# Six of eight output tiles of a sliding attention turned and gated inside its own stage, two within the projection

## The chip, the core and the metric

The kernel runs on one core of one Trainium2 chip. Its engines are TensorE (PE, the matrix engine; PEld is its weight loads), VectorE (DVE), ScalarE (ACT), GpSimd (POOL) and SyncE (SP, which issues the loads of weights). The metric is the device time of one execution in microseconds (us); less is better. The inputs are float32, and the result is compared with a float32 reference.

## What is computed

Two transformer blocks over 512 tokens of width 1024. The change concerns the second layer of the first block, of which this is the core (16 heads of width 64 in 8 pairs, a window of 128 tokens):

```python
def odd_layer(h, w_in, b_in, sinks, w_out):
    proj = h @ w_in + b_in
    q, k, v, g = jnp.split(proj, ODD_SPLITS, axis=-1)
    ...
    o = sliding_window_attention(q, k, v, sinks, alibi_slopes(SW_HEADS))
    return (o * jax.nn.silu(g)) @ w_out
```

The output o is [512 tokens, 1024]. The projection by w_out contracts over the 1024 columns, so o has to be turned: eight row tiles of 128 columns, each four 128x128 transposes. Each turned tile is multiplied by silu(g), and then split.

## The kernel before

Every large product is made in three matmuls (`product`, L230 to L232): each float32 operand is split into a high part, which is the operand rounded to the type fp32r, and the rest, its low part. A weight unit of 128x1024 comes by DMA from SP (`stream`), ACT copies its high part (`cut_high`, L213), and DVE or POOL subtracts it from the whole to give the low part (`cut_low`, L218). There are 3 raw and 2 cut buffers. An operand from the kernel itself is split in the same way.

The program is a list of stages. All stages of one call of `run` stand in one block, in which each engine works through its own list in order and waits only on semaphores. Between two blocks stands a barrier of all engines (L239, L250). One of these barriers lies between the sliding attention and the projection of its output.

**The sliding attention** (`attend_pairs`, tag "sw") has 32 units: 8 pairs of heads by 4 tiles of 128 tokens. It is a pipeline over 35 steps. In step s PE makes the scores of unit s (L1015), then a part of the filler, then the values of unit s-3 (L1032) and the transposes of the probabilities of unit s-2 (L1042), then more filler. DVE adds the mask and finds the maximum (L1139), ACT makes the exponentials (L1079 for the sink, L1082) and copies the turned probabilities out of PSUM (L1068, L1072), and DVE scales the values by the reciprocal of the sum (L1113, L1114, L1124) into `o_tok`. Out of order nothing can pass: PE writes the values of a unit only when DVE has taken those of the unit before.

**The filler** of this stage (`fill_c`) is the last part of the input projection: the eight 128-row tiles of the gate g, each of eight products, 64 turns in all. Turns are dealt over 34 of the steps, so that nearly every step has two. They alternate between PSUM banks 6 and 7. DVE adds the bias to each finished tile and writes it to `gT` (L572). The weight units of the filler are cut by ACT and POOL. `fill_c.starts` says at which turns ACT and DVE have a part in it: every eighth.

**After the barrier** comes `Turn` with a gate, then `Combine` ("out_c"). Turn makes all 32 transposes of `o_tok` into the eight PSUM banks (L671). ACT makes silu of the eight tiles of `gT` in place (L677), then copies the high parts (L685) to `h_hi`. DVE multiplies each turned tile by its gate (L696), and POOL subtracts to give the low parts `h_lo` (L707). Combine makes 8 x 8 products, k outermost: the first product of k = 0 in bank b waits until the turned tile there has been gated (`wait_bank`), and the first product of a k waits until the low part of tile k is there (`out_lo`). Then DVE adds the result to `x`, and a norm follows.

## Time and profile before

| | us |
|---|---|
| three runs | 1633.97, 1627.95, 1633.12 (median 1633.12) |
| the profiled execution | 1628.3 |
| its span in the trace | 1626.5 |
| sliding attention, about | 576.7 to 674.6 of the span |
| from its last value matmul to the first product of out_c | 674.62 to 683.51 |

The 1.8 us between the execution and its span lie outside the trace. All times in the rows below are us from the span's start. A row of the timeline has start, duration, engine, line, operation and tiles; xN merges N neighbours, and the duration then runs from the start of the first to the end of the last; the bracket is the idle time of the engine before it and who ended it.

### The profile page before, as it was taken

The numbers are of one execution on the slowest core, as the hardware profiler recorded it, in microseconds if no ns is written. First come the engines' busy times: TensorE is split into PE (matmuls) and PEld (weight loads), VectorE is DVE, ScalarE is ACT, GpSimd is POOL, SyncE is SP. The second block draws the span as 40 slices with busy tenths as digits, with TensorE's granted clock in tenths as the row PEclk, the third lists the DMA queues.
The fourth block names the chain that finished last, engine by engine and source line by source line (L and its number), as shares of the span: only waits on it lengthen the run. The fifth ranks groups of instructions, "written<-read, shape, count | busy, mean of one in ns | idle before, by whom it ended". The sixth has DMA issues, their size and how long they took to land. (4 is left out here: it accounts for less than half of the span.)

```text
span 1626.5 us, 20633 instructions
## 1 busy us (share of the span) xinstructions
PE 1551.9 (95%) x7858; PEld 1268.9 (78%) x7858; DVE 806.1 (50%) x1611; ACT 663.3 (41%) x1369; POOL 224.5 (14%) x138
## 2 busy tenths in 40 slices
PE   7999999989899999989999999989998999999997
PEld 6888777777787889877878877768766888888886
DVE  3222288757734565446534476746555333333224
ACT  4222355565423366634235643553245322322112
POOL 0000022155300011310012233222100000000000
PEclk9999999999999999999999999989998999999999
DMA  5322211111322431123421221113220232223232
GB/s 209 98 97 96 89 61 53 40 53 52 113 95 68 147 91 40 40 78 119 143 78 65 91 66 65 42 51 104 91 65 26 93 102 93 102 92 103 91 104 78
DMA packets 39778, 137.60 MB, mean 85 GB/s; under 512 B 4929, under 2 KB 5313, under 8 KB 39553
## 3 DMA queue, kind: packets, MB, share of 16 engines
q1 hardware_dynamic: 33984, 123.75, 23.0%
q10 hardware_dynamic: 5696, 12.55, 2.5%
q8 instruction: 63, 1.03, 0.3%
q14 instruction: 35, 0.28, 0.1%
HBM read 128.02 MB, written 2.10 MB: 80 GB/s over the span
## 5 line engine op out<-in xcount | busy, mean ns | idle before, releaser
L213 ACT ACTIVATE cut_hi<-raw 128x1024 fp32r<-128x1024 f32 x228 | 241.8, 1060 | 605.9 <-PE ps L230 596.9
L230 PE MATMUL ps<-h_hi,cut_hi 128*128 128x512 f32 (+1 forms) x1120 | 450.5, 402 | 10.9 <-DVE arena L1230 6.1
L218 DVE TENSOR_TENSOR cut_lo<-raw,cut_hi 128x1024 fp32r<-128x1024 f32 x172 | 212.9, 1238 | 467.4 <-ACT cut_hi L213 465.6
L232 PE MATMUL ps<-h_hi,cut_lo 128*128 128x512 f32 (+1 forms) x1120 | 436.8, 390 | 0.0
L231 PE MATMUL ps<-h_lo,cut_hi 128*128 128x512 f32 (+1 forms) x1120 | 436.8, 390 | 0.0
L230 PEld LDWEIGHTS ps<-h_hi,cut_hi 128*128 128x128 f32 x1120 | 211.8, 189 | 75.3 <-issue 23.2
L232 PEld LDWEIGHTS ps<-h_hi,cut_lo 128*128 128x128 f32 x1120 | 211.6, 189 | 45.2
L231 PEld LDWEIGHTS ps<-h_lo,cut_hi 128*128 128x128 f32 x1120 | 212.0, 189 | 37.4
L218 POOL TENSOR_TENSOR cut_lo<-raw,cut_hi 128x1024 fp32r<-128x1024 f32 x56 | 133.7, 2388 | 684.2 <-ACT cut_hi L213 684.2
L230 PE MATMUL ps<-cut_hi,h_hi 128*128 128x512 f32 (+1 forms) x368 | 143.4, 390 | 9.4 <-DVE cut_lo L218 7.2
L232 PE MATMUL ps<-cut_hi,h_lo 128*128 128x512 f32 (+1 forms) x368 | 142.3, 387 | 0.0
L231 PE MATMUL ps<-cut_lo,h_hi 128*128 128x512 f32 (+1 forms) x368 | 142.0, 386 | 0.0
L230 PEld LDWEIGHTS ps<-cut_hi,h_hi 128*128 128x128 f32 x368 | 69.6, 189 | 25.5 <-issue 6.3
L1032 PEld LDWEIGHTS ps<-arena,scr 128*128 128x128 f32 x528 | 70.7, 193 | 15.0 <-ACT scr L1068 6.2
L232 PEld LDWEIGHTS ps<-cut_hi,h_lo 128*128 128x128 f32 x368 | 69.4, 189 | 14.1
L231 PEld LDWEIGHTS ps<-cut_lo,h_hi 128*128 128x128 f32 x368 | 69.6, 189 | 13.5
L1032 PE MATMUL ps<-arena,scr 128*128 128x64 f32 x528 | 71.8, 273 | 3.9 <-ACT scr L1068 2.1
L230 PE MATMUL ps<-cut_hi,ff_hi 128*128 128x512 f32 x176 | 68.5, 389 | 1.4 <-DVE cut_lo L218 1.4
L231 PE MATMUL ps<-cut_lo,ff_hi 128*128 128x512 f32 x176 | 68.5, 389 | 0.0
L232 PE MATMUL ps<-cut_hi,ff_lo 128*128 128x512 f32 x176 | 68.5, 389 | 0.0
L1082 ACT ACTIVATE scr<-scr,small 128x256 f32<-128x256 f32 (+3 forms) x112 | 56.8, 508 | 0.0
L1889 POOL TENSOR_TENSOR small<-small 128x1 f32<-128x1 f32 x4 | 2.2, 548 | 364.6 <-DVE small L1901 364.6
(324 smaller groups left out, 2055.0 us busy)
## 6 DMA issues: line engine op xcount, KB each, us to landing
raw<-weights SPq DMA_DIRECT2D x228, 512.0 KB, 3.3
scr<-scr ACTq DMA_DIRECT2D x34, 64.0 KB, 3.6
x<-x_in SPq DMA_DIRECT2D x4, 512.0 KB, 6.1
x<-x_in ACTq DMA_DIRECT2D x1, 2048.0 KB, 8.4
q_stack<-qT_lo ACTq DMA_DIRECT2D x16, 128.0 KB, 2.3
out<-x SPq DMA_DIRECT2D x4, 512.0 KB, 2.6
consts<-tables ACTq DMA_DIRECT2D x1, 1732.0 KB, 7.9
big_row<-big_in ACTq DMA_DIRECT2D x2, 512.0 KB, 6.7
```

Source lines behind the costliest of these rows:

```text
L213: act.activation(cut_hi[:, u % CUT, :], raw[:, u % RAW, :], ACT.Copy).then_inc(hi_ready, 1)
L218: eng.tensor_tensor(cut_lo[:, u % CUT, :], raw[:, u % RAW, :], cut_hi[:, u % CUT, :].bitcast(F32), ALU.subtract).then_inc(lo_ready, 1)
L230: a = pe.matmul(out, left[0], right[0], start=start, stop=False)
L231: pe.matmul(out, left[0], right[1], start=False, stop=False)
L232: return a, pe.matmul(out, left[1], right[0], start=False, stop=stop)
L1032: last = pe.matmul(ps[:, 5, m * 64:m * 64 + 64], pT(m)[:, b * P:(b + 1) * P], u["v"][b][m], start=b == 0, stop=b == nb - 1)
L1082: last = act.activation(prob(i, m), score(i, m) if whole else prob(i, m), ACT.Exp, bias=stat(NMAX, i, m), scale=1.0 if whole else -1.0, ac ...
L1889: pool.tensor_tensor(rs[:, 32 + t:33 + t], ms[:, 32 + t:33 + t], neg_half[:, 0:1], ALU.pow)\
```

## The change

Of the eight row tiles of `o_tok`, the first six are turned, gated and split inside the attention's stage, behind the filler's turns (`GatesAndTurns` takes the place of `fill_c` as filler and drives it). Tile k is turned at turn 20 + 8k, four steps or more after its units have been written, into the one of banks 6 and 7 that is free between two gate tiles. The product that next starts in that bank waits for DVE's gating of the tile. The other two tiles are turned in the first round of the projection (`LastTurns`, `OutC`), after its fourth product; banks 6 and 7 are used there, and the products that start in them wait until both tiles are gated.

The gate is no longer silu by ACT's function. It is tanh(g/2) by ACT into a scratch tile `tanh_c`, then (tanh + 1) * g by DVE (`gate_scale`, both inputs in SBUF), then the product with the turned tile times 0.5 (`gate_pair`). `yc_hi` lies where the low parts of the queries lay (so it waits for `queries_c`), `yc_lo` where the gate lay. In the stage POOL makes six low parts between its cuts of weights. For 13 positions (7 tanh, 6 high parts) ACT has a new operation in the stage, and for 13 (7 scalings, 6 gatings) DVE.

```diff
--- before.py
+++ after.py
@@ -279,7 +279,7 @@
             old_sems.clear()
         class Part:
-            cuts = 0
+            cuts = made = 0
...
@@ -622,8 +622,8 @@
                         self.before.wait_bank(pe, b)
                     starts = k not in ws
                     if starts:
-                        if self.before and k < self.before.nk:
-                            pe.wait_ge(self.before.out_lo, k + 1)
+                        if self.before and self.before.made <= k < self.before.nk:
+                            pe.wait_ge(self.before.out_lo, k + 1 - self.before.made)
                         ws[k] = unit(pe, self.u0 + k)
                     a, z = product(pe, ps[:, b, :], [v[:, t * P:(t + 1) * P] for v in self.y(k)],
                                    [v[:, half * 512:(half + 1) * 512] for v in ws[k]], k == 0, k == self.nk - 1)
@@ -632,9 +632,12 @@
                     if k == self.nk - 1:
                         z.then_inc(self.done, 1)
-            def dve(self, dve):
+            def before_sums(self, dve):
                 for k in range(1, self.nk):
                     cut_low(dve, self.u0 + k)
+            def dve(self, dve):
+                self.before_sums(dve)
                 if self.x_back:
                     dve.wait_ge(x_loaded, self.x_back)
                 for t in range(NT):
@@ -1858,14 +1861,161 @@
                                   out=o_tok[:, t, h * 64:(h + 2) * 64],
                                   sink=[row("sinks")[:, h + m:h + m + 1] for m in range(2)],
                                   neg_sink=[neg_sink[:, h + m:h + m + 1] for m in range(2)]))
-        fill_c.span = len(units) + 2
+        yc_hi, yc_lo = at("yc_hi", [P, 8, S], F32R, ARENA), at("yc_lo", [P, 8, S], F32R, ARENA + 5632)
+        tanh_c = part(16384, [2, S])
+        tc_act_out, tc_dve_out, tc_turned = (sem("tc_" + m) for m in ("act_out", "dve_out", "turned"))
+        def turn_pair(pe, k, turned):
+            for t in range(NT):
+                last = pe.transpose(ps[:, 6 + (k + 1) % 2, t * P:(t + 1) * P], o_tok[:, t, k * P:(k + 1) * P], ident)
+            last.then_inc(turned, 1)
+        def gate_tanh(act, j, tanh):
+            act.activation(tanh_c[:, j % 2, :], gT[:, j, :], ACT.Tanh, scale=0.5).then_inc(tanh, 1)
+        def gate_scale(dve, j, scaled):
+            dve.scalar_tensor_tensor(gT[:, j, :], tanh_c[:, j % 2, :], 1.0, gT[:, j, :], ALU.add, ALU.mult)\
+               .then_inc(scaled, 1)
+        def gate_pair(dve, k, gated):
+            dve.scalar_tensor_tensor(gT[:, k, :], ps[:, 6 + (k + 1) % 2, :], 0.5, gT[:, k, :], ALU.mult, ALU.mult)\
+               .then_inc(gated, 1)
+        class GatesAndTurns(Part):
+            n = cuts = fill_c.n
+            u0, pe_turns, span = fill_c.u0, fill_c.pe_turns, len(units) + 2
+            early = 6
+            plan = {8 * f: "unit" for f in range(8)}
+            plan.update({8 * j + 10: f"tanh {j}" for j in range(7)})
+            plan.update({8 * j + 12: f"scale {j}" for j in range(7)})
+            plan.update({8 * k + 21: f"gate {k}" for k in range(early)})
+            plan.update({8 * k + 23: f"high {k}" for k in range(early)})
+            steps = sorted(plan)
+            starts = tuple(steps)
+            def count(self, what):
+                kinds = ("tanh", "high") if what.startswith(("tanh", "high")) else ("scale", "gate")
+                return [self.plan[f] for f in self.steps if self.plan[f].startswith(kinds)].index(what) + 1
+            def pe(self, pe):
+                gate_turns = fill_c.pe(pe)
+                for f in range(self.pe_turns):
+                    k = (f - 20) // 8
+                    if f % 8 == 4 and 0 <= k < self.early:
+                        pe.wait_ge(sliding.outputs[0], 4 * k + 4)
+                        pe.wait_ge(fill_c.out_dve, k + 2)
+                        turn_pair(pe, k, tc_turned)
+                    if f % 8 == 0 and 3 <= f // 8 < 3 + self.early:
+                        pe.wait_ge(tc_dve_out, self.count(f"gate {f // 8 - 3}"))
+                    next(gate_turns)
+                    yield
+            def act(self, act):
+                gates = fill_c.act(act)
+                for f in self.steps:
+                    what, _, i = self.plan[f].partition(" ")
+                    if what == "unit":
+                        next(gates)
+                    elif what == "tanh":
+                        act.wait_ge(fill_c.out_dve, int(i) + 1)
+                        if int(i) >= 2:
+                            act.wait_ge(tc_dve_out, self.count(f"scale {int(i) - 2}"))
+                        gate_tanh(act, int(i), tc_act_out)
+                    elif what == "high":
+                        act.wait_ge(tc_dve_out, self.count("gate " + i))
+                        act.wait_ge(queries_c, 32 * (int(i) + 1))
+                        act.activation(yc_hi[:, int(i), :], gT[:, int(i), :], ACT.Copy).then_inc(tc_act_out, 1)
+                    yield
+                for _ in gates:
+                    pass
+            def dve(self, dve):
+                gates = fill_c.dve(dve)
+                for f in self.steps:
+                    what, _, i = self.plan[f].partition(" ")
+                    if what == "unit":
+                        next(gates)
+                    elif what == "scale":
+                        dve.wait_ge(tc_act_out, self.count("tanh " + i))
+                        gate_scale(dve, int(i), tc_dve_out)
+                    elif what == "gate":
+                        dve.wait_ge(tc_turned, int(i) + 1)
+                        dve.wait_ge(tc_dve_out, self.count("scale " + i))
+                        gate_pair(dve, int(i), tc_dve_out)
+                    yield
+                for _ in gates:
+                    pass
+            def low(self, pool, k):
+                pool.wait_ge(tc_act_out, self.count(f"high {k}"))
+                pool.tensor_tensor(yc_lo[:, k, :], gT[:, k, :], yc_hi[:, k, :].bitcast(F32), ALU.subtract)
+            def pool(self, pool):
+                for f in range(1, self.n + 1):
+                    if f >= 4:
+                        self.low(pool, f - 4)
+                    cut_low(pool, self.u0 + f)
+                for k in range(self.n - 3, self.early):
+                    self.low(pool, k)
+        sliding = attend_pairs("sw", units, 2 * P, fill=GatesAndTurns(), rest=stacks)
         run(Setup(), norm_a, first_projection, Lambda(), Emptied(first_projection), first_attention, gates, DtAndScale(), TokenMajor(), Chunks(), out_a, norm_c,
             in_c, KeyCopies(),
-            Emptied(in_c, 8), attend_pairs("sw", units, 2 * P, fill=fill_c, rest=stacks))
+            Emptied(in_c, 8), sliding)
         recycle()
-        turn_c = Turn("oc", lambda t, k: o_tok[:, t, k * P:(k + 1) * P], lambda k: (h_hi[:, k, :], h_lo[:, k, :]), 8,
-                      gate=lambda k: gT[:, k, :])
-        out_c = Combine("out_c", "out_c", lambda k: (h_hi[:, k, :], h_lo[:, k, :]), 8, before=turn_c)
+        oc_act_out, oc_turned, oc_gated, oc_lo = (
+            sem("oc_" + m) for m in ("act_out", "turned", "gated", "lo"))
+        class LastTurns(Part):
+            made, nk, out_lo = 6, 8, oc_lo
+            def wait_bank(self, pe, b):
+                if b == 4:
+                    for k in (6, 7):
+                        turn_pair(pe, k, oc_turned)
+                if b >= 6:
+                    pe.wait_ge(oc_gated, 3 if b == 6 else 2)
+            def pool(self, pool):
+                for k in (6, 7):
+                    pool.wait_ge(oc_act_out, k - 4)
+                    pool.tensor_tensor(yc_lo[:, k, :], gT[:, k, :], yc_hi[:, k, :].bitcast(F32), ALU.subtract)\
+                        .then_inc(oc_lo, 1)
+        class OutC(Combine):
+            def act(self, act):
+                gate_tanh(act, 7, oc_act_out)
+                cut_high(act, self.u0 + 1)
+                for k in (6, 7):
+                    act.wait_ge(oc_gated, k - 4)
+                    act.activation(yc_hi[:, k, :], gT[:, k, :], ACT.Copy).then_inc(oc_act_out, 1)
+                for k in range(2, self.nk):
+                    cut_high(act, self.u0 + k)
+            def before_sums(self, dve):
+                dve.wait_ge(oc_act_out, 1)
+                gate_scale(dve, 7, oc_gated)
+                cut_low(dve, self.u0 + 1)
+                for k in (6, 7):
+                    dve.wait_ge(oc_turned, k - 5)
+                    if k == 7:
+                        dve.wait_ge(oc_gated, 1)
+                    gate_pair(dve, k, oc_gated)
+                for k in range(2, self.nk):
+                    cut_low(dve, self.u0 + k)
+        last_turns = LastTurns()
+        out_c = OutC("out_c", "out_c", lambda k: (yc_hi[:, k, :], yc_lo[:, k, :]), 8, before=last_turns)
         class RowNorm(Part):
...
-        run(turn_c, out_c, norm_m, Mixer())
+        run(last_turns, out_c, norm_m, Mixer())
```

Order on PE in the attention's stage, at the first of the six places (scores, filler, values, transposes of one step). Before:

```order
L1015 MATMUL ps<-k_his,q_stack 128x256 [waits queries_c,sw_maxed]
L1015 MATMUL ps<-k_los,q_stack 128x256
L1015 MATMUL ps<-k_his,q_stack 128x256
L1015 MATMUL ps<-k_los,q_stack 128x256
L230 MATMUL ps<-h_hi,cut_hi 128x512
L231 MATMUL ps<-h_lo,cut_hi 128x512
L232 MATMUL ps<-h_hi,cut_lo 128x512
L1032 MATMUL ps<-arena,scr 128x64 [waits sw_out,sw_pT_out]
L1032 MATMUL ps<-arena,scr 128x64
L1042 MATMUL ps<-consts,scr 128x128 [waits sw_pT_out,sw_expd]
L1042 MATMUL ps<-consts,scr 128x128 x3
```

After (L1018, L1035 and L1045 are L1015, L1032 and L1042 of before):

```order
L1018 MATMUL ps<-k_his,q_stack 128x256 [waits queries_c,sw_maxed]
L1018 MATMUL ps<-k_los,q_stack 128x256
L1018 MATMUL ps<-k_his,q_stack 128x256
L1018 MATMUL ps<-k_los,q_stack 128x256
L1870 MATMUL ps<-consts,arena 128x128 [waits in_c2_out_dve,sw_out]
L1870 MATMUL ps<-consts,arena 128x128 x3
L230 MATMUL ps<-h_hi,cut_hi 128x512
L231 MATMUL ps<-h_lo,cut_hi 128x512
L232 MATMUL ps<-h_hi,cut_lo 128x512
L1035 MATMUL ps<-arena,scr 128x64 [waits sw_out,sw_pT_out]
L1035 MATMUL ps<-arena,scr 128x64
L1045 MATMUL ps<-consts,scr 128x128 [waits sw_pT_out,sw_expd]
```

Four transposes (L1870) now stand ahead of the filler's product, with a wait for the attention's output and for the gate tile of the bank.

Order on PE around the barrier. Before:

```order
L1032 MATMUL ps<-arena,scr 128x64 [waits sw_out,sw_pT_out]
L1032 MATMUL ps<-arena,scr 128x64 x3
L239 UNCONDITIONAL_BRANCH
L250 UNCONDITIONAL_BRANCH [waits barrier_Pool_Activation_PE_DVE_SP_release]
L671 MATMUL ps<-consts,arena 128x128 x32
L230 MATMUL ps<-cut_hi,h_hi 128x512 [waits lo_ready,oc_out_lo,oc_gated]
L231 MATMUL ps<-cut_lo,h_hi 128x512
L232 MATMUL ps<-cut_hi,h_lo 128x512
L230 MATMUL ps<-cut_hi,h_hi 128x512 [waits oc_gated]
```

After:

```order
L1035 MATMUL ps<-arena,scr 128x64 x3
L239 UNCONDITIONAL_BRANCH
L250 UNCONDITIONAL_BRANCH [waits barrier_Pool_Activation_PE_DVE_SP_release]
L230 MATMUL ps<-cut_hi,yc_hi 128x512 [waits lo_ready]
...
L232 MATMUL ps<-cut_hi,yc_lo 128x512
L1870 MATMUL ps<-consts,arena 128x128 x8
L230 MATMUL ps<-cut_hi,yc_hi 128x512
...
L232 MATMUL ps<-cut_hi,yc_lo 128x512
L230 MATMUL ps<-cut_hi,yc_hi 128x512 [waits oc_gated]
```

The 32 transposes are gone from behind the barrier; the first product waits for the weights alone, eight transposes come after the twelfth matmul, and the wait for the gated tiles is at the seventh bank.

Order on ACT around the barrier. Before:

```order
L1068 ACTIVATE scr<-ps 128x512 [waits sw_valued,sw_turned] x2
L239 UNCONDITIONAL_BRANCH
L256 UNCONDITIONAL_BRANCH [waits barrier_Pool_Activation_PE_DVE_SP_release]
L677 ACT_TABLE_LOAD
L677 ACTIVATE arena<-arena 128x512 x8
L685 ACTIVATE h_hi<-arena 128x512 [waits oc_gated] x8
L213 ACTIVATE cut_hi<-raw 128x1024 [waits raw_loaded1]
```

After (L1071 is L1068 of before, L1934 the high part of tile 5, L1874 the tanh of tile 7, L2001 the high parts of tiles 6 and 7):

```order
L1071 ACTIVATE scr<-ps 128x512 [waits sw_valued,sw_turned]
L1934 ACTIVATE yc_hi<-arena 128x512 [waits queries_c,tc_dve_out]
L1071 ACTIVATE scr<-ps 128x512 [waits sw_valued,sw_turned]
L239 UNCONDITIONAL_BRANCH
L256 UNCONDITIONAL_BRANCH [waits barrier_Pool_Activation_PE_DVE_SP_release]
L1874 ACTIVATE arena<-arena 128x512
L213 ACTIVATE cut_hi<-raw 128x1024 [waits raw_loaded1]
L2001 ACTIVATE yc_hi<-arena 128x512 [waits oc_gated] x2
```

The table load and seven of eight gate operations no longer stand ahead of the cut of the second weight unit. No table load stands anywhere in the stage now, and of the later ones one less (that of L2273).

## Rows read from the trace of the kernel before

**Rows 1.** The page: busy time of each engine, share of the span, instructions.

```profile
PE 1551.9 (95%) x7858; PEld 1268.9 (78%) x7858; DVE 806.1 (50%) x1611; ACT 663.3 (41%) x1369; POOL 224.5 (14%) x138
```

**Rows 2.** Busy time by stretch: stretch, length, PE, PEld, DVE, ACT, POOL, clock, DMA.

```profile
576.00:676.00 100.00, 97.24 (x663) 87.31 (x662) 57.98 (x237) 68.66 (x244) 19.10 (x8) 1.00 0.17 53
...
676.34:679.75 3.41, 3.41 (x18) 3.41 (x17) 1.75 (x3) 3.40 (x6) 0.00 (x0) 0.50 0.00 0
```

**Rows 3.** Waits, 576 to 676: who for whom, total us, times, longest.

```profile
DVE scr L1139 <- PE ps L1015: 25.8, 27, 1.3
ACT scr L1068 <- PE ps L1042: 20.0, 20, 2.1
DVE arena L1124 <- PE ps L1032: 11.8, 13, 2.1
...
PEld ps L1032 <- issue: 1.7, 1, 1.7
```

**Rows 4.** Timeline of PE within the attention's stage.

```profile
658.11 0.61 PE L1042 MATMUL ps<-consts,scr 128*128 128x128 f32 x4
658.47 0.47 PE L230 MATMUL ps<-h_hi,cut_hi 128*128 128x512 f32 x1
658.78 0.39 PE L231 MATMUL ps<-h_lo,cut_hi 128*128 128x512 f32 x1
659.01 0.39 PE L232 MATMUL ps<-h_hi,cut_lo 128*128 128x512 f32 x1
...
659.72 0.40 PE L230 MATMUL ps<-h_hi,cut_hi 128*128 128x512 f32 x1
659.96 0.40 PE L231 MATMUL ps<-h_lo,cut_hi 128*128 128x512 f32 x1
```

**Rows 5.** Timeline of all engines around the barrier.

```profile
673.52 1.10 PE L1032 MATMUL ps<-arena,scr 128*128 128x64 f32 x8
...
674.94 0.74 DVE L572 TENSOR_SCALAR arena<-ps,cols 128x512 f32<-128x512 f32 x1
675.97 1.28 ACT L677 ACT_TABLE_LOAD   x1 [2.51 <-PEq L239]
...
676.01 5.35 PE L671 MATMUL ps<-consts,arena 128*128 128x128 f32 x32 [1.39 <-PEq L239]
677.26 4.27 ACT L677 ACTIVATE arena<-arena 128x512 f32<-128x512 f32 x8
678.00 4.88 DVE L696 SCALAR_TENSOR_TENSOR arena<-ps,arena 128x512 f32<-128x512 f32 x8 [2.33 <-ACT arena L677]
681.44 4.26 ACT L685 ACTIVATE h_hi<-arena 128x512 fp32r<-128x512 f32 x8
682.13 12.00 POOL L707 TENSOR_TENSOR h_lo<-arena,h_hi 128x512 fp32r<-128x512 f32 x8 [14.87 <-ACT h_hi L685]
...
683.51 0.47 PE L230 MATMUL ps<-cut_hi,h_hi 128*128 128x512 f32 x1 [2.15 <-DVE arena L696]
```

**Rows 6.** Timeline in a later stage: products at the low clock; a table load.

```profile
838.12 0.63 PE L231 MATMUL ps<-h_lo,cut_hi 128*128 128x512 f32 x1
838.54 0.63 PE L232 MATMUL ps<-h_hi,cut_lo 128*128 128x512 f32 x1
...
839.26 1.28 ACT L2273 ACT_TABLE_LOAD   x1
```

**Rows 7.** Line L1113 (min/median/max ns), and timelines of POOL and DVE.

```profile
L1113 DVE TENSOR_TENSOR small<-small x32: 148/156/1837, 586.4 to 672.7; 128x2 f32<-128x2 f32 x32
...
639.88 2.38 POOL L218 TENSOR_TENSOR cut_lo<-raw,cut_hi 128x1024 fp32r<-128x1024 f32 x1 [10.63 <-ACT cut_hi L213]
...
640.44 1.84 DVE L1113 TENSOR_TENSOR small<-small 128x2 f32<-128x2 f32 x1
...
690.65 2.34 DVE L218 TENSOR_TENSOR cut_lo<-raw,cut_hi 128x1024 fp32r<-128x1024 f32 x1 [2.40 <-ACT cut_hi L213]
696.09 1.23 DVE L218 TENSOR_TENSOR cut_lo<-raw,cut_hi 128x1024 fp32r<-128x1024 f32 x1 [3.10 <-ACT cut_hi L213]
```

More of the change, by code:

```diff
@@ L2870, in dve @@
                                           ff[0][:, j - 1, :].bitcast(F32), ALU.subtract).then_inc(self.lo, 1)
-        class GatedUnits:
+        class GatedUnits(Part):
             nk, out_lo = NFF, FeedForward.lo
```

## The prediction

> **What bounds the kernel now.** I read the page first: PE is busy for 95% of the span, every other engine for about half or less [rows 1]. So only PE's idle time and PE's work count. Then the stage: from 576 to 676 PE is busy 97.24 of 100 us at the full clock, and of what is left 1.39 is the barrier [rows 2, 5]. Among the waits of that stretch the long ones are DVE and ACT waiting for PE: 25.8 us for scores, 20.0 us in 20 waits for turned probabilities, 11.8 us for values; the longest wait of PE's own side is 1.7 us, once, at the start [rows 3]. The stage is bound by PE's issue. A busy PE need not be PE at its peak, so I looked at the spacing: operations follow each other without a hole [rows 4].
>
> Around the barrier it is different. The last value matmuls end at 674.62 (673.52 + 1.10). PE resumes at 676.01, turns 32 blocks in 5.35 us, and stands idle for another 2.15 us to 683.51 [rows 5]. What it waits for there is a chain on other engines: ACT's table load, eight silus until about 681.4, the first high part, and POOL's first low part from 682.13, 1.5 us long on average (12.00 / 8). The reader is to see 683.51 - 674.62 = 8.89 us in which no product runs.
>
> **What goes.** All 8.89 us are replaced. Behind the barrier the first product needs only weights, which POOL cuts within the stage, and high and low parts of tile 0, made some twenty steps earlier.
>
> **What stays or comes in their place.**
> 1. The barrier's gap. It hangs on DVE, which scales the last values and then adds the last bias until 675.68 (674.94 + 0.74) [rows 5]. Nothing of that changes: 1.39 us. The new work ahead of the barrier (gating and high part of tile 5, POOL's 1.5 us for its low part) comes at turns 61 and 63, one to two steps ahead of the last values, where ACT has its longest waits of 2.1 us [rows 3]; cost 0, and if that cover is gone, at most POOL's 1.5.
> 2. Eight transposes on PE in the first round. Four take 0.36 from the first start to the next product's start, and that product's second matmul follows after 0.31 in place of 0.24 [rows 4]. The 32 behind the barrier average 0.167, part of them at half clock [rows 5]. So eight cost between 0.8 and 1.3; I take 0.9, nearest to the row at full clock.
> 3. The clock. In before the granted clock is at the lower level (0.50, that is 1.2 GHz) from 676.34 to 679.75, 3.41 us, after PE had run small value matmuls and then been idle for 1.39 us [rows 2, 5]. There it slowed only transposes, which had 2.15 us of cover behind them. Now products stand in that place. At the low level two matmuls of a product start 0.42 apart (838.12, 838.54) in place of 0.23 (658.78, 659.01) [rows 4, 6], so 3.41 us do the work of 3.41 x 0.23 / 0.42 = 1.87, a loss of 1.5 to 1.6 with the rounding of the spacings; I take 1.6. It may also not fall: 0 to 1.6.
> 4. The wait at banks 6 and 7. From the barrier ACT needs 0.6 for the tanh of tile 7 and 1.05 for the cut, DVE 0.7 for the scaling and 1.23 for its cut, until about 3.0 us. The transposes end at 4 x 0.69 + 0.9 = 3.7 us (a product is three matmuls 0.23 apart) (full clock), the two gatings of 0.61 (4.88 / 8 [rows 5]) at 5.0, and PE reaches the seventh bank at 3.7 + 2 x 0.69 = 5.1. At the low clock PE is later still. Cost 0; the upper bound is what DVE would add if its cut took 2.34 instead of 1.23 [rows 7], 1.1.
> The last two tiles' low parts are needed at k = 6, over 30 us later: 0. The sum behind the last values: 1.39 + 0.9 + 1.6 = 3.9, a gain of 8.89 - 3.9 = 5.0 us.
>
> **What is added to the stage.** PE gets six times four transposes, and PE is the bound there. Each group costs 0.36 + 0.07 = 0.43 by [rows 4], 0.67 by the mean behind the barrier; I take 0.45, in all 2.7 us (2.6 to 4.0). Below, 0 would need holes in PE's issue that the rows don't show.
> ACT gets 13 operations of 0.6 us, DVE 13 of 0.61 to 0.7, POOL 6 of 1.5: 8, 9 and 9 us in 100. They hide behind PE: ACT's filler stands ahead of its wait for turned probabilities, which is 1.0 us on average (20.0 / 20 [rows 3]) and takes up 0.6. At no step do the weight cut and a tanh or high part meet (turns 0, 2 and 7 of every 8). DVE has up to 1.3 us of two new operations in one step; it waits for scores 0.96 us on average (25.8 / 27), and again for values. Of the queues that the filler drives, the weights' is the one to look at: from the fourth unit on POOL makes a low part ahead of each cut. That cut can't start before ACT's high part of the unit, by when the low part is done, and PE wants the unit eight turns on. SP's loads wait for these cuts and keep their time. 0.
>
> ACT's table loads: the one at L677 lies in the 8.89 already; that at L2273 (1.28 us [rows 6]) stood beside products of PE: 0, at best -1.3.
>
> **Sum.** 2.7 - 5.0 = -2.3 us: the profiled execution would go from 1628.3 to 1626.0. The executions shown lie at 1628 and at 1633 to 1634, with no profile of the upper pair. The median is 1633.12; the mean of the three and the profiled one is 1630.8. Since I can't say on which side a new median falls, I set the change against 1630.8: 1628.5.
>
> **A rule beside the trace.** [Rows 7] show DVE's addition of two columns taking 1.84 us instead of 0.156 while POOL cuts weights (640.44, inside 639.88 to 642.26), and a cut of DVE's at 2.34 beside POOL against 1.23 alone; in the stage PE did not stop for it. The Trainium skill, GPSIMD Engine Reference, section 1 (Specifications), states that POOL shares its SBUF interfaces with VectorE and contends with its instructions that have two SBUF inputs. By that rule, and the trace agrees, the change is worse than its counts: seven scalings are of that kind, and six more POOL operations can hold DVE's additions. It is the mechanism of the slower rival.
>
> **Rivals.**
> - **The clock holds** (25%). The fall came after a mix of small matmuls and idle time; products right behind the barrier are denser than transposes. Then term 3 is 0: -3.9, 1626.9.
> - **The transposes in the stage are free** (7%). For it: PE's loads are busy 87 of 100, not 97 [rows 2]. Against: the spacing. -5.0 to -6.6, 1625.8 to 1624.2.
> - **DVE becomes late in the stage** (10% in some measure, 5% in full). PE may write values only when DVE has taken the last ones. If POOL's six low parts and the seven scalings collide, each scaling costs 0.7 + 0.55 (half of 2.34 - 1.23) and each gating 0.61, and with no slack left all reach PE: 7 x 1.25 + 6 x 0.61 = 12.4. It decides from the point at which DVE's additional work in a step exceeds its waits of about 1 us for scores plus 0.9 for values (11.8 / 13 [rows 3]). Then 12.4 + 2.7 - 5.0 = +10.1: 1640.9. Against: an addition held for 1.84 us now costs PE nothing.
> - **The gain is used up by another wait** (13%): at banks 6 and 7, or with the barrier held by POOL, 1.1 + 1.5 on top of term 3, and the transposes at 0.67 a group: 1.3 + 2.6 - 2.3 = +1.6, 1632.4.
> - **The tanh does not do what it says**: if it needed another table than the exponentials, two loads of 1.28 for each of seven would come into the stage, 18 us on ACT and up to +15.7. The order of the changed kernel has no table load in the stage, so under 1%. The Trainium skill, ScalarE: Activation LUTs, section "Table sets: the hidden batching unit", lists tanh in the set of exp; the rows of this trace do not show it.
>
> **Chances.** The forecast has 45%. Range: from the lower executions less 3.9 to 5.0 (1623 to 1624) to the upper ones unchanged (1634): 1623.5 to 1634. About 0.5% (8.2 us) is what a measurement of this kernel can tell from no change. No likely case is that large by itself; with the spread of 6 us between executions, the faster cases may show as over 0.5%: 14%. Slower by over 0.5%: 5%, the third rival in full. Within: 81%.
>
> **What would show it.** In the profile after: 24 transposes of the new line within the stage and PE still without holes there, the stage 2.7 us longer; ACT's waits for turned probabilities down by up to 8 us in total; one gap of about 1.4 at the barrier and then products at once; eight transposes behind the fourth product and no wait at the seventh; the low clock over the first products, matmuls 0.42 apart. It is wrong if PE waits for DVE (L1124 of before) or ACT (L1068) inside the stage, if the gap at the barrier grows over 2 us, or if the stage grows by less than 1.5 us.

## The result, and the profile after

| | median of | us | lowest to highest |
|---|---|---|---|
| before | 9 | 1631.12 | 1627.12 to 1635.56 |
| after | 9 | 1625.32 | 1623.25 to 1625.82 |

The ratio is 0.9953, 95% interval 0.9936 to 0.9971. The median fell by 5.8 us; the prediction had 2.3. The profiled execution took 1623.25 us, its span 1621.6.

The page of after, busy time of each engine:

```profile
PE 1547.7 (95%) x7858; PEld 1265.0 (78%) x7858; DVE 808.4 (50%) x1619; ACT 660.6 (41%) x1367; POOL 222.7 (14%) x138
```

Against [rows 1] PE has the same 7858 instructions and is busy for 4.2 us less. The work is the same, so some of it ran faster. That is the first sign of a clock.

The waits of after in its attention stage, 578 to 679 (who for whom, total us, times, longest):

```profile
DVE scr L1142 <- PE ps L1018: 22.8, 27, 1.3
ACT scr L1071 <- PE ps L1045: 18.1, 18, 1.6
DVE arena L1127 <- PE ps L1035: 7.9, 9, 2.1
...
PEld ps L1035 <- issue: 1.7, 1, 1.7
...
PE ps L1035 <- DVE arena L1127: 1.3, 1, 1.3
```

The three long waits of [rows 3] (25.8, 20.0, 11.8) have shrunk to 22.8, 18.1, 7.9: DVE and ACT took the new work out of their waits for PE. The single wait of PE for DVE, 1.3 us some ten us into the stage, is there in before too. In the stage's middle PE looks like this (start, duration, engine, line, operation):

```profile
608.75 0.29 PE L1018 MATMUL ps<-k_los,q_stack 128*128 128x256 f32 x1
608.88 0.60 PE L1870 MATMUL ps<-consts,arena 128*128 128x128 f32 x4
609.23 0.48 PE L230 MATMUL ps<-h_hi,cut_hi 128*128 128x512 f32 x1
609.55 0.39 PE L231 MATMUL ps<-h_lo,cut_hi 128*128 128x512 f32 x1
```

From the four transposes' start to the product's is 0.35, and the product's second matmul follows after 0.32 instead of 0.23: the form of [rows 4]. No hole opened.

Around the barrier, timeline of after (the bracket is idle time before, and who ended it):

```profile
677.59 1.10 PE L1035 MATMUL ps<-arena,scr 128*128 128x64 f32 x8
...
679.01 0.74 DVE L572 TENSOR_SCALAR arena<-ps,cols 128x512 f32<-128x512 f32 x1
...
680.09 0.47 PE L230 MATMUL ps<-cut_hi,yc_hi 128*128 128x512 f32 x1 [1.39 <-PEq L239]
...
681.56 0.63 PE L232 MATMUL ps<-cut_hi,yc_lo 128*128 128x512 f32 x1
...
681.99 0.63 PE L230 MATMUL ps<-cut_hi,yc_hi 128*128 128x512 f32 x1
...
684.49 1.03 PE L1870 MATMUL ps<-consts,arena 128*128 128x128 f32 x8
685.13 1.29 DVE L1881 SCALAR_TENSOR_TENSOR arena<-ps,arena 128x512 f32<-128x512 f32 x2 [2.23 <-PE ps L1870]
...
685.28 0.47 PE L230 MATMUL ps<-cut_hi,yc_hi 128*128 128x512 f32 x1
...
686.75 0.40 PE L230 MATMUL ps<-cut_hi,yc_hi 128*128 128x512 f32 x1
```

The line whose additions POOL holds up, in after (min, median, max ns), and one of POOL's new low parts:

```profile
L1116 DVE TENSOR_TENSOR small<-small x32: 148/155/1833, 587.9 to 676.8; 128x2 f32<-128x2 f32 x32
```

```profile
675.48 1.26 POOL L1958 TENSOR_TENSOR yc_lo<-arena,yc_hi 128x512 fp32r<-128x512 f32 x1 [4.56 <-ACT yc_hi L1934]
```

The addition is held as long as in before (1833 against 1837 ns, [rows 7]). Back to PE: the last values end at 678.69 and the first product starts 1.39 later, not 8.89 [rows 5]. Eight transposes take 0.79 to the next product's start. The seventh bank (686.75) has no bracket: no wait. Matmuls run at the low clock, 0.43 apart (681.56, 681.99), over these 3.41 us. The window, with its granted clock third from the end:

```profile
681.00:684.41 3.41, 3.41 (x10) 2.58 (x9) 1.65 (x2) 0.64 (x1) 0.00 (x0) 0.50 0.00 0
```

The same pieces of the program in the two traces, read from the starts of the same matmuls ("end" of the eighth product is the start of its last matmul):

| us | before | after | change |
|---|---|---|---|
| start of the span to the first score | 576.77 | 578.32 | +1.55 |
| first score to start of the last value group | 97.57 | 100.10 | +2.53 |
| from there to the end of the eighth product of k = 0 | 14.49 | 9.48 | -5.01 |
| the other products and the norm's start | 49.04 | 49.18 | +0.14 |
| the rest of the program to PE's last matmul | 881.16 | 876.89 | -4.27 |
| PE's last to the end of the span | 7.47 | 7.63 | +0.16 |

The two rows that the change touches give -2.5, where -2.3 was forecast. But not one instruction differs up to the first score, and in the rest only a table load is gone; still these two rows move by +1.55 and -4.27. The rest of each, by the windows of before and of after:

```profile
737.88:1619.03 881.15, 850.40 (x4265) 694.35 (x4266) 410.51 (x775) 322.68 (x567) 95.08 (x56) 0.98 0.26 84
```

```profile
737.08:1613.97 876.89, 843.07 (x4265) 688.30 (x4266) 410.47 (x775) 321.33 (x566) 95.07 (x56) 0.99 0.26 85
```

The same 4265 matmuls, DVE and POOL alike to 0.04 us, and PE busy for 7.3 us less at a mean clock of 0.99 against 0.98. The low stretches themselves, first of before, then of after:

```profile
737.88:741.15 3.27, 3.27 (x8) 2.59 (x9) 3.27 (x6) 3.27 (x7) 0.00 (x0) 0.50 0.49 160
836.73:840.14 3.41, 3.41 (x11) 2.93 (x11) 0.00 (x0) 2.30 (x5) 0.00 (x0) 0.50 0.46 154
1085.90:1096.14 10.24, 5.91 (x29) 5.44 (x28) 8.98 (x21) 4.60 (x10) 1.37 (x2) 0.50 0.00 1
1150.76:1154.17 3.41, 3.41 (x10) 2.63 (x8) 3.38 (x6) 2.11 (x3) 0.00 (x0) 0.50 0.36 135
1232.68:1242.92 10.24, 8.07 (x29) 6.04 (x29) 3.26 (x6) 2.85 (x4) 0.00 (x0) 0.50 0.01 2
```

```profile
732.20:735.61 3.41, 3.40 (x17) 3.00 (x16) 2.19 (x5) 2.11 (x4) 0.55 (x1) 0.50 0.00 0
834.60:838.01 3.41, 3.41 (x11) 2.73 (x11) 0.00 (x0) 2.85 (x8) 0.00 (x0) 0.50 0.49 154
1083.77:1090.60 6.83, 2.92 (x14) 2.95 (x15) 5.88 (x14) 2.30 (x4) 1.37 (x2) 0.50 0.00 0
```

In the rest before has 30.6 us at the low level and after 10.2; the first stretch of after lies just ahead of the rest, in the row of +0.14.

Followed matmul by matmul, after gains 1.30 of its 4.27 us at before's stretch from 737.88, 0.5 at the one from 1085.90, nothing at the one from 1150.76 (what the products lose there a later wait gives back), and 2.15 at the one from 1232.68; 0.4 comes between 831 and 834, without a low clock. So some 3.9 of the 4.27 us lie in the stretches. So the question for the experiments: is that a gift of this pair of executions, or does it belong to the kernels?

### The profile page after: what moved, and what is told of

Its sections match the earlier page's. It is cut to its first block and busy times, and to the rows that moved or that the text cites. A ratio compares the mean times of both kernels' runs of the same rounds, so it can differ in the third digit from the quotient of the medians.

```text
span 1621.6 us, 20651 instructions
## 1 busy us (share of the span) xinstructions
PE 1547.7 (95%) x7858; PEld 1265.0 (78%) x7858; DVE 808.4 (50%) x1619; ACT 660.6 (41%) x1367; POOL 222.7 (14%) x138
## 5 line engine op out<-in xcount | busy, mean ns | idle before, releaser
L230 PE MATMUL ps<-cut_hi,h_hi 128*128 128x512 f32 (+1 forms) x304 | 117.5, 387 | 7.5 <-DVE cut_lo L218 7.5
L232 PE MATMUL ps<-cut_hi,h_lo 128*128 128x512 f32 (+1 forms) x304 | 116.6, 384 | 0.0
L231 PE MATMUL ps<-cut_lo,h_hi 128*128 128x512 f32 (+1 forms) x304 | 116.6, 384 | 0.0
L1035 PEld LDWEIGHTS ps<-arena,scr 128*128 128x128 f32 x528 | 69.9, 191 | 14.7 <-ACT scr L1071 6.0
L1035 PE MATMUL ps<-arena,scr 128*128 128x64 f32 x528 | 70.9, 271 | 3.9 <-ACT scr L1071 2.1
L230 PEld LDWEIGHTS ps<-cut_hi,h_hi 128*128 128x128 f32 x304 | 57.1, 188 | 20.2 <-issue 6.1
L232 PEld LDWEIGHTS ps<-cut_hi,h_lo 128*128 128x128 f32 x304 | 57.1, 188 | 11.4
L231 PEld LDWEIGHTS ps<-cut_lo,h_hi 128*128 128x128 f32 x304 | 57.1, 188 | 11.1
```

Source lines behind the costliest of these rows:

```text
L230: a = pe.matmul(out, left[0], right[0], start=start, stop=False)
L231: pe.matmul(out, left[0], right[1], start=False, stop=False)
L232: return a, pe.matmul(out, left[1], right[0], start=False, stop=stop)
L1035: last = pe.matmul(ps[:, 5, m * 64:m * 64 + 64], pT(m)[:, b * P:(b + 1) * P], u["v"][b][m], start=b == 0, stop=b == nb - 1)
```

## Experiments

Below, "low-clock time" of an execution is worked out from its mean granted clock: (1 - clock) x 2 x span, since a stretch at 0.50 lacks half. "Local" is the time from the first score to the end of the eighth product of k = 0: 112.07 in before, 109.58 in after. Means, with their standard errors, are used where executions are compared, because they spread over 6 to 16 us. All executions of before taken beside these kernels (85) have a mean of 1632.3 (1632.2 with the 12 of its repeat), those of after (21, with the repeat) 1623.8 ± 0.5.

### 1. Both kernels again

Both kernels as they are, each against before.

> The kernel before, unchanged, as a control. Theory L (the change itself gives 2.5 us at the attention and its projection, and the rest of the measured difference is low-clock stretches of TensorE elsewhere, which differ from execution to execution): ratio 1.000 within 0.003, executions spread over 1627 to 1636 us, and a profile in which the distance from the last product of out_c to the end of the program differs by 1 to 5 us from that of the first profile of the same kernel (881.2 us from the first product of the next stage), with other low-clock stretches. Theory R (the rest of the program is itself faster in the changed kernel): that distance is again 881.2 within 0.5 us.

> The changed kernel, unchanged, as a control in the same session. Theory L: 1623 to 1626 us again, ratio near 0.996, and from the first score of the attention to the end of the first eight products again 109.6 us (112.1 in before); the distance from the first product of the next stage to the end is no longer 876.9 but moves with the low-clock stretches. Theory R: that distance is again 876.9 within 0.5 us.

Measured: before 1630.71 (12 executions, ratio 0.9999, 0.9977 to 1.0020), after 1623.62 (12, ratio 0.9939, 0.9918 to 0.9961). The gain is real and larger than 2.3. Local repeated to 0.02 us: 112.05 and 109.59, the latter again with the low clock behind the barrier. The rest of the program did not repeat: 888.33 in this trace of before (37.6 us low), 879.43 in this one of after (27.3 low). One kernel's rest differs from itself by 7.2 us and the other's by 2.5.

### 2. The last bias ahead of the last scaling

```diff
                             next(beside, None)
+                        if tag == "sw" and step == n + LAG - 1:
+                            for _ in filler:
+                                pass
                     for _ in filler or ():
```

The changed kernel; DVE now adds the last bias before it scales the last values, so that it reaches the barrier earlier.

> The changed kernel, with DVE's last bias of the filler (0.74 us) ahead of the scaling of the last values instead of behind it. The barrier's gap on TensorE hangs on DVE: it goes from 1.39 to about 0.7 us, so -0.7 us against the changed kernel. If the low-clock stretch behind the barrier (1.6 us) needs the longer gap, it goes too: -2.3. If the gap hangs on something else: 0.

The timeline:

```profile
673.58 1.10 PE L1035 MATMUL ps<-arena,scr 128*128 128x64 f32 x8
673.63 0.75 DVE L572 TENSOR_SCALAR arena<-ps,cols 128x512 f32<-128x512 f32 x1 [0.78 <-PE ps L232]
...
674.79 0.29 DVE L1127 TENSOR_TENSOR arena<-ps,small 128x128 f32<-128x128 f32 x1
...
675.42 0.47 PE L230 MATMUL ps<-cut_hi,yc_hi 128*128 128x512 f32 x1 [0.73 <-PEq L239]
```

The gap is 0.73, the clock holds, and local is 107.30, 2.3 less than after: 0.7 from the gap, 1.6 from the clock. The barrier's gap did hang on DVE's bias: the first product starts 0.34 behind DVE's last operation here (675.08) as in after (679.75). That the shorter gap is what holds the clock is not shown, since the clock also held in four of seven traces with 1.39. But the whole took 1625.49 (12, ratio 0.9964, 0.9944 to 0.9983), mean 1625.2 ± 0.8: not faster than after. The local gain of this trace did not reach the total; the means lie 1.4 ± 0.9 us the other way.

### 3. The eight transposes ahead of the first product

```diff
             def wait_bank(self, pe, b):
-                if b == 4:
+                if b == 0:
                     for k in (6, 7):
```

> The changed kernel with its last eight transposes directly behind the barrier in place of behind the fourth product. TensorE has the same work. From the last values to the end of the first eight products: 9.2 us now (1.39 + 7.82). If the low clock costs by the work it falls on, and falls again, the eight transposes take about twice 0.9 and the products lose the rest: again 9.2 within 0.3. DVE's gating is ready earlier, so no wait at the seventh bank in either. If the low clock did not fall this time: 7.6.

One execution, 1626.97. From the last values to the end of the eighth product took 1.39 + 0.82 + 5.33 = 7.54 us with no low clock; after had 1.39 + 7.82 = 9.21. The eight transposes cost 0.82, and the low clock behind the barrier 9.21 - 7.54 = 1.67.

### 4. Only the tanh, behind the barrier

```diff
+        class TanhTurn(Turn):
+            def silus(self, act):
...
+                for k in range(self.nk):
+                    act.activation(tanh_c[:, k, :], self.gate(k), ACT.Tanh, scale=0.5).then_inc(self.silued, 1)
+            def dve(self, dve):
+                for k in range(self.nk):
...
+                    dve.scalar_tensor_tensor(self.gate(k), tanh_c[:, k, :], 1.0, self.gate(k), ALU.add, ALU.mult)\
+                       .then_inc(oc_scaled, 1)
...
+                    dve.scalar_tensor_tensor(self.gate(k), ps[:, k, :], 0.5, self.gate(k), ALU.mult, ALU.mult)\
+                       .then_inc(self.gated, 1)
```

The kernel before with the new form of the gate and nothing moved.

> The kernel before with one part of the change alone: behind the barrier the gate is made as tanh of the half by ScalarE and (tanh + 1) times g by DVE, in place of silu; all 32 transposes stay there. If the chain behind the barrier is what the products wait for, the table load of 1.28 us leaves it and the first product comes about 1.2 us earlier after the last values (7.7 in place of 8.89 us), of which DVE's doubled work takes back up to 0.5 at the last banks. Ratio about 0.9995. If the changed kernel's gain outside the stage came from the table loads, this kernel shows it too: ratio about 0.997.

```profile
673.46 4.27 ACT L1874 ACTIVATE arena<-arena 128x512 f32<-128x512 f32 x8 [2.51 <-PEq L239]
673.48 3.69 PE L671 MATMUL ps<-consts,arena 128*128 128x128 f32 x32 [1.38 <-PEq L239]
...
680.23 0.47 PE L230 MATMUL ps<-cut_hi,h_hi 128*128 128x512 f32 x1 [3.06 <-DVE arena L1883]
...
688.26 2.23 DVE L218 TENSOR_TENSOR cut_lo<-raw,cut_hi 128x1024 fp32r<-128x1024 f32 x1 [1.64 <-ACT cut_hi L213]
690.64 0.76 PE L230 MATMUL ps<-cut_hi,h_hi 128*128 128x512 f32 x1 [3.00 <-DVE cut_lo L218]
```

No table load stands ahead of the tanh, and the first product comes 0.76 us earlier. But 16 operations of DVE now stand ahead of its cut of the second weight unit, and PE waits for it. Total 1636.41 (12), ratio 1.0020 (1.0002 to 1.0037): slower, by 0.2%. Moving is what pays, not the tanh; the tanh lets the gates be made in the stage without a table load there. In passing: 32 transposes took 3.69 us here at the full clock, 5.35 in before, of which 3.41 were at the low one.

### 5. Does the price of the stage lie in the transposes?

```diff
+                        for t in range(NT):
+                            pe.transpose(ps[:, 6 + (k + 1) % 2, t * P:(t + 1) * P], o_tok[:, t, k * P:(k + 1) * P], ident)
                         turn_pair(pe, k, tc_turned)
```

> The changed kernel with each of the six groups of four transposes in the attention's stage issued twice, into the same bank (the result is unchanged). It doubles the cost that the prediction put at 0.45 us a group and that came out as 2.53 / 6 = 0.42. If PE's own issue is the price, the stage, from the first score matmul to the start of the last value matmuls, goes from 100.10 to 102.5 to 102.7. If part of the price was the wait of the first transpose for its bank or the change of operands around the group, the second four cost less: below 102.0. If the additional operations of ACT, DVE and POOL had made part of the 2.53, also below 102.0.

```profile
606.42 0.60 PE L1915 MATMUL ps<-consts,arena 128*128 128x128 f32 x4
606.86 0.60 PE L1870 MATMUL ps<-consts,arena 128*128 128x128 f32 x4
607.21 0.47 PE L230 MATMUL ps<-h_hi,cut_hi 128*128 128x512 f32 x1
```

The stage took 102.67 against 100.10: +2.57, 0.43 a group, the same as the first set's 2.53. (One execution, 1631.27.) A second set that adds no wait and no work for other engines costs as much as the first, so PE's issue is the whole price.

### 6. Is there slack left on ACT?

```diff
+                        if int(i) < 5:
+                            act.activation(spare[:, int(i), :], gT[:, int(i), :], ACT.Tanh, scale=0.5)
                         gate_tanh(act, int(i), tc_act_out)
```

(`spare` is a scratch tile of its own.)

> The changed kernel with the tanh of the first five gate tiles made once more in the stage, into a scratch place that nothing reads (the result is unchanged). It adds 5 x 0.6 us to ACT ahead of its copies of the turned probabilities. If ACT's work hides behind PE as the prediction has it (an average wait of ACT for the turned probabilities of 1.0 us in both traces), the stage stays at 100.1 and ACT's waits for PE in it fall by 2 to 3 us. If the 13 additional operations of ACT already used the slack up, each of the five costs PE up to 0.6: stage up to 103.1.

```profile
ACT scr L1071 <- PE ps L1045: 16.9, 17, 1.6
```

ACT was busy for 77.42 us of the stage instead of 75.1, its wait for the turned probabilities fell from 18.1 to 16.9 (and that of L1075 by 1.2), and the stage stayed at 100.10. (One execution, 1623.88.) The slack holds, with room.

### 7. The place of the rest

Five kernels add nothing but matmuls of 512 columns behind the barrier, 4, 11 or 15 of them, whose sums are overwritten: in after ahead of the third product, in before ahead of the eighth. In their expectations R is the theory that the rest takes the same time wherever it starts, P that which of its stretches run at the low clock depends on when it starts.

```diff
+                    if k == 0 and b == 2:
+                        for _ in range(self.pad):
+                            pe.matmul(ps[:, b, :], self.y(0)[0][:, t * P:(t + 1) * P],
+                                      ws[0][0][:, half * 512:(half + 1) * 512], start=True, stop=True)
```

> The changed kernel with eleven more matmuls (the first of a product, issued again and overwritten) in the first round of out_c: TensorE work of 11 x 0.227 = 2.5 us, which puts all that follows back to where it stands in the kernel before. Theory R (what follows is itself faster in the changed kernel): its 1624.9 us (median of 21 executions so far) plus 2.5 = 1627.4. Theory P (what follows loses more or less at the low clock according to where it stands against what precedes; the change moved it by -2.5 us to a better place): the time of the kernel before again, about 1631 to 1632, so +6 to +7 us for 2.5 us of work, and its wider spread.

> The changed kernel with fifteen such matmuls, 3.4 us of work. Theory R: 1624.9 + 3.4 = 1628.3, 0.9 us more than with eleven. Theory P: what follows no longer stands where it stands in the kernel before; if it stands better again, the time is about 1628, 3 us less than with eleven, although there is more work.

> The kernel before with four such matmuls in the eighth bank of the first round, 0.9 us of work. Theory R: 1632.0 + 0.9, so 1632.9 (ratio 1.0006). Theory P: the place is another one, and the time may go down although there is more work: about 1628 to 1629 (ratio 0.998).

> The changed kernel with four more matmuls of 512 columns (about 0.9 us) ahead of the third product behind the barrier; their sums are overwritten. Theory R (the rest of the program takes the same time wherever it starts): the mean of the executions goes from 1623.8 to 1624.7, or to 1623.1 if the low clock at the barrier goes with it. Theory P (which stretches of the rest run at the low clock depends on when it starts): the mean lands off these by 2 us or more, on either side; by the neighbours (11 more matmuls: 1629.2; none: 1623.8) I expect 1626 to 1629. The profile shows the first product to the eighth at 5.33 + 0.9 = 6.2 us, or 7.8 + 0.9 with the low clock.

> The kernel before with eleven more matmuls of 512 columns (about 2.5 us) ahead of the eighth product behind the barrier; their sums are overwritten. Theory R: the mean of the executions goes from 1632.2 to 1634.7. Theory P: off 1634.7 by 2 us or more on either side; four more matmuls gave 1628.2 where R wanted 1633.1. If the place alone counts, the rest now starts 2.5 us later than in the kernel before and nothing else differs: the low stretches of the rest in the profile are others than the seven of the kernel before.

Each added matmul took 0.23 at the full clock. Medians, of 12 executions each: after with 4 more 1627.09 (ratio 0.9975, 0.9955 to 0.9995), with 11 more 1628.93 (0.9986, 0.9968 to 1.0004), with 15 more 1628.65 (0.9977, 0.9955 to 0.9999); before with 4 more 1627.92 (0.9980, 0.9960 to 0.9999), with 11 more 1631.87 (1.0002, 0.9981 to 1.0023).

R falls: before with 0.9 us more work is 4 us faster (mean 1628.2 ± 0.9 against 1632.3), after with 0.9 more is 4.6 slower (1628.4 ± 0.8 against 1623.8). What differs is low-clock time. The rest of after with 4 more, window and low stretches:

```profile
737.99:1624.45 886.46, 853.11 (x4265) 695.80 (x4266) 410.46 (x775) 321.39 (x566) 95.12 (x56) 0.98 0.26 84
```

```profile
834.71:841.54 6.83, 6.83 (x20) 5.42 (x19) 0.00 (x0) 2.85 (x8) 0.77 (x1) 0.50 0.22 77
1053.16:1063.40 10.24, 10.02 (x93) 7.26 (x92) 2.74 (x13) 4.98 (x16) 3.52 (x2) 0.50 0.17 53
1087.30:1100.95 13.65, 8.85 (x54) 8.18 (x55) 8.55 (x23) 6.53 (x14) 1.37 (x2) 0.50 0.00 1
1121.43:1124.84 3.41, 3.41 (x10) 2.67 (x9) 1.04 (x2) 0.00 (x0) 0.00 (x0) 0.50 0.49 156
```

34.1 us low, and 9.6 us longer than after's rest with 10.2. The rest of before with 4 more:

```profile
740.09:1617.27 877.18, 842.96 (x4265) 688.46 (x4266) 410.20 (x775) 322.56 (x567) 95.11 (x56) 0.99 0.25 85
```

10.2 us low (two stretches), as in after, and 0.3 us from it in length, though it starts 3.0 us later. Over all 14 traces a line fits: rest = 873.3 + 0.34 x its low-clock time, with a deviation of 1.7 us and a correlation of 0.85.

The executions say the same. I fitted all whose clock was recorded (202; not the nine of before in the first comparison) with one slope for low-clock time and a level for each kernel: 0.32 ± 0.02 us of time for each us at the low clock. The level, that is the time at equal low-clock time, can then be set beside the local change of the traces without a low clock at the barrier:

| kernel | mean us | low-clock time, us | level against before | local change |
|---|---|---|---|---|
| before | 1632.2 | 43.2 | 0 | 0 |
| before, 4 more | 1628.2 | 28.5 | +0.8 ± 0.8 | +0.9 |
| before, 11 more | 1632.3 | 35.6 | +2.6 ± 0.7 | +2.5 |
| tanh only | 1635.5 | 42.7 | +3.4 ± 0.7 | +4.1 |
| after | 1623.8 | 32.6 | -5.0 ± 0.6 | -4.1 |
| after, 4 more | 1628.4 | 41.2 | -3.2 ± 0.7 | -3.2 |
| after, 11 more | 1629.2 | 39.1 | -1.6 ± 0.7 | -1.6 |
| after, 15 more | 1628.2 | 34.4 | -1.2 ± 0.7 | -0.7 |
| bias ahead | 1625.2 | 34.6 | -4.3 ± 0.7 | -4.8 |

(-4.1 is 107.98 - 112.07: after's local of 109.58 with full-clock products would be 107.98. The low clock stood behind the barrier in the traces of after, its repeat and its version with four more matmuls, and not in those with 11 and 15, nor in experiments 5 and 6. In the trace of before with 11 more it fell over the first products: local is 4.05 above before's there, and 2.5 is that without the 1.6.)

(For tanh only, local goes on to the third k, past the waits for weights: 124.29 against 117.74, less 2.49 by which the low clock stretched the products of the second k.) All eight levels lie within 1.5 errors of the local change. So a kernel's time here is, to about 1 us, its local work plus about a third of its low-clock time, and that second part moves by up to 15 us of low clock (28.5 to 43.2, errors of 1 to 3), 4.8 us of time, for 0.9 us of added matmuls. One slope for all is a simplification: among the executions of before it is 0.38 ± 0.03, among those of after 0.17 ± 0.05. At after's mean low-clock time the level of after against before is then -4.3 by before's slope; at before's mean it is -6.6 by after's.

The low-clock time did not follow the amount added in any simple way. For after with 11 more R wanted 1627.4 and P 1631 to 1632, and the mean is 1629.2 ± 0.9; with 15 more R's 1628.3 came out (1628.2 ± 1.1). P misses in the traces too. Before with 11 more was to have other low stretches than before. It has the two of 10.24 us in the same places, 348 and 495 us from the start of the rest, although its rest starts 2.7 us later. And the rests of after's repeat (first line) and of after with 11 more (second line) start within 0.01 us of each other:

```profile
736.83:1616.26 879.43, 849.00 (x4266) 693.14 (x4266) 410.48 (x775) 321.23 (x566) 95.12 (x56) 0.98 0.26 84
```

```profile
736.84:1615.39 878.55, 844.75 (x4266) 689.32 (x4266) 410.25 (x775) 321.15 (x566) 95.10 (x56) 0.99 0.25 84
```

The one has 27.3 us low, the other 13.7. So the start of the rest within the span does not settle which stretches fall. What does hold is the mean of a kernel: four batches of before, on two chips, had 41.3 to 44.1 us at the low clock, before with four more 28.5 ± 2.7. Why a given stretch falls or not, and how an edit shifts the mean, stays open.

## Why the prediction was right and where it was wrong

- **The stage, +2.7:** measured +2.53, and the stage was 100.09 to 100.13 in all eight traces with six groups. 0.45 a group was 0.42, and experiment 5 shows that it is issue.
- **What goes, 8.89, and the gap of 1.39:** both as forecast, twice. Experiment 2 shows that the gap hangs on DVE's last bias.
- **Eight transposes, 0.9:** 0.82. **No wait at banks 6 and 7:** none.
- **Low clock behind the barrier, 1.6 or 0:** 1.67 where it fell. It fell in three of seven traces with the gap of 1.39 and products right behind it, so the 25% for the rival "the clock holds" looks too little; neither is the rule.
- **The added work of ACT, DVE and POOL, 0:** nothing reached PE. POOL's six low parts took 1.3 us each rather than 1.5, and DVE's short additions were held at most 1.83 us, as before. The slower rival asked for DVE to run out of its waits; they shrank by 6.9 us in all (25.8 + 11.8 to 22.8 + 7.9) and stayed long. The Trainium skill, GPSIMD Engine Reference, section 1 (Specifications), states that POOL shares its SBUF interfaces with VectorE and contends with VectorE instructions that have two SBUF inputs. The trace agrees: an addition of two columns took 1.83 us beside POOL's cut (from 643.28, the cut from 642.72 to 645.10), and another 0.98 beside one of the new low parts (from 640.80, the low part from 640.48 to 641.76), but here the held operations had cover.
- **The table load of L2273, 0:** PE's rest shows no shift at it beyond the clock (after stands 1.65 us ahead of before at 836.69 and 1.68 at 841.14).
- **The step that failed is the sum:** "2.7 - 5.0 = -2.3 us: the profiled execution would go from 1628.3 to 1626.0". It let term 3 stand for all that the clock can do, and so priced low-clock time only in the 3.41 us behind the barrier, taking the rest of the program at its old time. Measured over all fitted executions the mean fell by 8.4 us (1632.2 to 1623.8): 5.0 ± 0.6 at equal low-clock time, which agrees with the local 4.1, and 3.4 from 10.6 us less low-clock time (10.6 x 0.32; 1.8 to 4.0 by the two kernels' own slopes). The trace of before had the rows for a warning: its low clock at 838.12 [rows 6] lies in a stage that the change does not touch, and the three executions spread over 6 us, which the prediction took as noise around a fixed kernel. Part of what moves a median is not noise: the mean low-clock time differs between kernels (43.2 ± 0.9 against 28.5 ± 2.7 for four matmuls more), so an edit can shift it. That the shift came out in favour of this edit was luck as far as the runs show.

Of the 5.8 us in the first comparison, then, 2.5 to 4.1 are what the edit removes; the remaining 1.7 to 3.3 another edit could take away again: the mean of after with four matmuls more, 0.9 us of work, is 4.6 us higher.

## What to carry to other kernels

Moving transposes and gates from behind a barrier into a stage that PE bounds pays when what they replace is a wait: the 8.89 us without a product, 32 transposes included, gave way to 2.5 + 0.8 us of issue and the gap of 1.39 that was part of them, with 1.67 more where the low clock fell. Read a trace of the new kernel piece by piece between the same instructions, and set the clock's stretches beside the pieces, before a total is put down to an edit: here a third of each microsecond of low clock went into the time, and the stretches differed between executions of one kernel, and in the mean between kernels 1 us apart. For differences under 0.5% fit time against low-clock time over many executions; the level left over agreed with the local change to about 1 us where the means were off by up to 5 (before with four more: -4.0, local +0.9).

## What the runs showed of the hardware that I had not expected

- The low-clock time of executions of one kernel ran from 16 to 49 us (before with 4 more) and from 23 to 56 us (before), and its mean from 28.5 to 43.2 between kernels that differ by four matmuls.
- One us at the low clock cost 0.32 us on average, well below the 0.45 that products lose (0.23 / 0.42 [rows 4, 6]), since part of it falls on idle PE: after's stretch at 1083.77 has PE busy for 2.92 of 6.83 us.
- Even the first 575 us, the same instructions in all kernels, took 574.3 to 578.8 us, with 0 to 10.2 us at the low clock in them.
